# Gate table in DRAM stored and loaded in runs of 1 KB, four expert groups to a load

**Trace summary.** The page is one execution under the profiler, slowest core; times in us unless marked ns, Lnnn a source line. Parts: engine busy times, 40 slices in busy tenths (PEclk is TensorE's granted clock), DMA queues, the critical chain, the costliest instruction groups (busy, mean ns, idle before and its releaser), DMA issues. The chain is left out here.

```text
span 3679.0 us, 37836 instructions
## 1 busy us (share of the span) xinstructions
PE 3285.2 (89%) x12485; PEld 2053.7 (56%) x12485; DVE 2531.3 (69%) x5332; ACT 817.9 (22%) x1825; POOL 1550.4 (42%) x1296
## 2 busy tenths in 40 slices
PE   8999978869988489899999676899999999999995
PEld 6776655546666355555555465455555555555552
DVE  6421965531134698799977698688888888888777
ACT  2221853321111122222222576000000000000000
POOL 0000000000000388778777344466666566656664
PEclk9999988879999699999999677999999999999997
DMA  3122100031211899999999679999999999999995
GB/s 119 48 75 82 30 2 1 1 97 35 64 68 63 284 341 343 348 347 350 351 345 339 218 277 322 370 399 386 394 393 397 396 391 397 392 398 388 403 399 211
DMA packets 390563, 943.99 MB, mean 257 GB/s; under 512 B 30900, under 2 KB 173492, under 8 KB 390408
## 3 DMA queue, kind: packets, MB, share of 16 engines
q0 software_dynamic: 184320, 671.17, 48.0%
q1 hardware_dynamic: 206088, 270.93, 21.2%
HBM read 899.65 MB, written 42.34 MB: 256 GB/s over the span
## 5 line engine op out<-in xcount | busy, mean ns | idle before, releaser
L725 PE MATMUL experts_h_ps<-mix_mix_t,experts_g_build 128*128 128x384 f32 x2048 | 683.5, 487 | 20.8 <-DMA experts_g_build<-gates_by_expert 20.8
L733 PE MATMUL experts_y_ps<-experts_g_build,experts_weighed_e 128*128 128x512 f32 x1536 | 680.2, 592 | 1.0 <-DVE experts_weighed_e L870 1.0
L243 POOL DMA_INDIRECT route_u_rows<-in_u,route_expert x256 | 307.3, 1200 | 788.4 <-DVE route_expert L134 686.0
L662 POOL DMA_INDIRECT experts_u_rows<-in_u,experts_expert_now x384 | 466.6, 1215 | 356.9 <-DVE experts_dots L876 237.5
L662 POOL DMA_INDIRECT experts_v_rows<-in_v,experts_expert_now x384 | 451.2, 1175 | 324.0 <-DVE experts_acc L885 218.6
L725 PEld LDWEIGHTS experts_h_ps<-mix_mix_t,experts_g_build 128*128 128x128 f32 x2048 | 390.1, 191 | 320.7 <-issue 62.1
L876 DVE CUSTOM_DVE_ANT_0 experts_u_rows<-experts_u_rows,experts_x_mid 128x1024 f32<-128x1024 f32 x384 | 461.0, 1222 | 145.0 <-DMA experts_u_rows<-in_u,experts_expert_now 143.1
L885 DVE SCALAR_TENSOR_TENSOR experts_acc<-experts_v_rows,experts_weight,experts_acc 128x1024 f32<-128x1024 f32 x384 | 492.8, 1283 | 86.9 <-DMA experts_v_rows<-in_v,experts_expert_now 64.5
L298 PE MATMUL route_y_ps<-route_v_rows,route_diag 128*128 128x512 f32 x1024 | 460.3, 601 | 31.7 <-DMA route_v_rows<-in_v,route_expert 25.8
L733 PEld LDWEIGHTS experts_y_ps<-experts_g_build,experts_weighed_e 128*128 128x128 f32 x1536 | 291.8, 190 | 341.7 <-issue 306.1
L243 POOL DMA_INDIRECT route_v_rows<-in_v,route_expert x256 | 308.8, 1206 | 84.3 <-issue 63.7
(11 more groups left out here) (302 smaller groups left out, 4105.2 us busy)
## 6 DMA issues: line engine op xcount, KB each, us to landing
experts_g_build<-in_u_t SPq DMA_DIRECT2D x128, 512.0 KB, 7.2
experts_g_build<-in_v SPq DMA_DIRECT2D x128, 512.0 KB, 9.7
gates_by_expert<-experts_g_build SPq DMA_DIRECT2D x6, 4096.0 KB, 33.2
experts_g_build<-gates_by_expert SPq DMA_DIRECT2D x64, 384.0 KB, 8.0
proj_w_raw<-in_w_in SPq DMA_DIRECT2D x6, 2048.0 KB, 7.9
merge_w_raw<-in_w_in SPq DMA_DIRECT2D x16, 512.0 KB
route_w_q<-in_w_q SPq DMA_DIRECT2D x8, 1024.0 KB, 13.0
experts_u_rows<-in_u,experts_expert_now POOLq DMA_INDIRECT x384, 7.9
```

What stands on the lines that cost most here:

```text
L243: nc.gpsimd.indirect_dma_start(rows[:, :], None, table, bass.IndirectOffsetOnAxis(ap=routes["expert"][:, t, at:at + 1], axis=0)).then_inc( ...
L662: nc.gpsimd.indirect_dma_start(rows[q % RING][:, :], None, table, bass.IndirectOffsetOnAxis(ap=expert_now[m][:, s:s + 1], axis=0)).then_in ...
L725: last = nc.tensor.matmul(h_ps[e % 2][:, 0:N_DENSE], u_e(e, k), x1t[:, k, DENSE_START:SEQ], start=(k == 0), stop=(k == KT - 1))
L733: last = nc.tensor.matmul(y_ps[t][c][:, :], weighed_e[e % 2][:, t * P:(t + 1) * P], v_e(e, c), start=False, stop=final)
```

**Timings so far.**

- time, median of 3 (lowest, highest): 3669.08 us (3668.58, 3670.86)
- the profiled execution: time, span: 3680.79 us, 3679.0 us
- PE, DVE, POOL busy: 89%, 69%, 42% of the span
- chain that ended last: PE, DVE, issue, DMA: 36%, 4%, 2%, 1%
- stores of the gate table: 6 of 4096 KB, median 33.2 us from issue to landing
- loads of the gate table: 64 of 384 KB, median 8.0 us from issue to landing
- loads of `u` and of `v` in the dense loop: 128 each of 512 KB, medians 7.2 and 9.7 us

**Computes.**

```python
def block(args):
    xb, eb, gb = args
    act = jax.nn.gelu(jnp.einsum('ted,td->te', u_tab[eb], xb), approximate=False)
    return jnp.einsum('te,ted->td', gb * act, v_tab[eb])
...
x = layer_norm(DN_ALPHA * x + y_peer.astype(x.dtype), ln2_g[l], ln2_b[l])
```

**Modification.** The table in DRAM has rows of four groups (4 x 64 gates, 1 KB) where it had rows of two (512 B). A store writes runs of 1 KB, and a load brings the gates of four groups instead of two (768 KB instead of 384 KB). There are two buffers for the gates, one of each in the two large buffers, where there were three. The gate load has semaphores of its own, for which VectorE waits in `weigh_e`; before, it counted on the semaphore of the even group's operands, for which TensorE waits in `product_h`. It is issued ahead of the operands of the first of its four groups instead of ahead of those of the second of two, and waits for the weighing of the group that used its buffer last. The lines of the loads themselves, of 512 KB each for `u` and `v`, stay.

```diff
--- before.py
+++ after.py
@@ -534,16 +534,16 @@
     flat = [b[:, :, :].rearrange("p a b -> p (a b)") for b in g_build]
     half = STREAMS // 2
     G_AT = half * 2 * D_MODEL
-    GELU_AT = G_AT + 2 * N_DENSE
+    QUAD = 4
+    GELU_AT = G_AT + QUAD * N_DENSE
 
     def part(e, at, width):
         r = e % STREAMS
         start = (r % half) * 2 * D_MODEL + at
         return flat[r // half][:, start:start + width]
 
-    def g_pair(e):
-        start = (G_AT, G_AT, GELU_AT + N_DENSE)[e % STREAMS // 2]
-        return flat[e % STREAMS // 2 % 2][:, start:start + 2 * N_DENSE].rearrange("p (b c) -> p b c", b=G_STORES)
+    def g_quad(j):
+        return flat[j // QUAD % 2][:, G_AT:G_AT + QUAD * N_DENSE].rearrange("p (b c) -> p b c", b=G_STORES)
 
     def u_e(e, k):
         return part(e, k * P, P)
@@ -551,11 +551,11 @@
     def v_e(e, c):
         return part(e, D_MODEL + c * HALF, HALF)
 
-    def g_e(e):
-        return g_pair(e)[:, :, (e % 2) * G_COLS:(e % 2 + 1) * G_COLS]
+    def g_e(j):
+        return g_quad(j)[:, :, (j % QUAD) * G_COLS:(j % QUAD + 1) * G_COLS]
 
     gelu_e = [f[:, GELU_AT:GELU_AT + N_DENSE] for f in flat]
-    assert GELU_AT + 3 * N_DENSE <= N_KEYS * G_COLS
+    assert GELU_AT + N_DENSE <= N_KEYS * G_COLS
     weighed_e = [st.sb(f"weighed_e{r}", [P, N_DENSE]) for r in range(2)]
     zero = st.sb("zero", [P, P])
     norm = LayerNormBuffers(st)
@@ -580,6 +580,7 @@
     g_out = st.sem("g_out")
     g_stored = [st.sem(f"g_stored{r}") for r in range(2)]
     e_in = [st.sem(f"e_in{r}") for r in range(STREAMS)]
+    g_in = [st.sem(f"g_in{r}") for r in range(2)]
     h_done = st.sem("h_done")
     gelu_done = st.sem("gelu_done")
     w_done = st.sem("w_done")
@@ -616,19 +617,19 @@
             g_view = gates_dram.rearrange("(b r i) c -> b i r c", b=G_STORES, i=N_KEYS)
             for b in range(G_STORES):
                 sp.wait_ge(g_out, (b + 1) * STORE_GROUPS)
-                sp.dma_start(g_view[b, :, :, :], g_build[b % 2][:, :, :].rearrange("p (r j) t -> p r (j t)", j=2)).then_inc(g_stored[b % 2], 16)
+                sp.dma_start(g_view[b, :, :, :], g_build[b % 2][:, :, :].rearrange("p (r j) t -> p r (j t)", j=QUAD)).then_inc(g_stored[b % 2], 16)
             for r in range(2):
                 sp.wait_ge(g_stored[r], 16 * G_STORES // 2)
             v_view = dram["v"].rearrange("(i j) d -> i (j d)", j=N_KEYS)
 
-            g_pairs = gates_dram.rearrange("(b r) c -> r b c", b=G_STORES)
+            g_quads = gates_dram.rearrange("(b r) c -> r b c", b=G_STORES)
 
             def load(h, e):
                 j = number(h, e)
                 sp.wait_ge(y_done, j + 1)
-                if e % 2 == 1:
-
-                    sp.dma_start(g_pair(e), g_pairs[bass.ds((j - 1) * (P // 2), P), :, :]).then_inc(e_in[(e - 1) % STREAMS], 16)
+                if j % QUAD == 0:
+                    sp.wait_ge(w_done, max(j - 2, 2))
+                    sp.dma_start(g_quad(j), g_quads[j // QUAD * P:(j // QUAD + 1) * P, :, :]).then_inc(g_in[j // QUAD % 2], 16)
                 sp.dma_start(part(e, 0, D_MODEL), dram["u_t"][bass.ds(j * P, P), :]).then_inc(e_in[e % STREAMS], 16)
                 sp.dma_start(part(e, D_MODEL, D_MODEL), v_view[:, bass.ds(j * D_MODEL, D_MODEL)]).then_inc(e_in[e % STREAMS], 16)
 
@@ -719,7 +720,7 @@
             def product_h(h, e):
                 j = number(h, e)
                 use = (h - 1) * (PER_ROUND // STREAMS) + e // STREAMS + 1
-                pe.wait_ge(e_in[e % STREAMS], use * (48 if e % 2 == 0 else 32))
+                pe.wait_ge(e_in[e % STREAMS], use * 32)
                 pe.wait_ge(gelu_done, j + 1)
                 for k in range(KT):
                     last = nc.tensor.matmul(h_ps[e % 2][:, 0:N_DENSE], u_e(e, k), x1t[:, k, DENSE_START:SEQ],
@@ -867,7 +868,8 @@
                 j = number(h, e)
                 dve.wait_ge(gelu_done, j + 3)
                 dve.wait_ge(y_done, j + STREAMS - 1)
-                v.tensor_tensor(in_blocks(weighed_e[e % 2][:, :]), in_blocks(gelu_e[e % 2]), g_e(e), ALU.mult).then_inc(w_done, 1)
+                dve.wait_ge(g_in[j // QUAD % 2], 16 * (j // (2 * QUAD) + 1))
+                v.tensor_tensor(in_blocks(weighed_e[e % 2][:, :]), in_blocks(gelu_e[e % 2]), g_e(j), ALU.mult).then_inc(w_done, 1)
 
             def dot(h, m, s):
                 q = m * TOPK + s
@@ -2175,7 +2177,7 @@
     x1_rows = nc.dram_tensor("x1_rows", (SEQ, D_MODEL), F32, kind="Internal").ap()
 
     dram["scores"] = nc.dram_tensor("scores_of_late_heads", ((PEER_HEADS - EARLY_HEADS) * MID_TILES, P, 2 * N_KEYS), F32, kind="Internal").ap()
-    gates_dram = nc.dram_tensor("gates_by_expert", (N_DENSE // G_COLS * (N_KEYS // 2) * N_KEYS, 2 * G_COLS), F32, kind="Internal").ap()
+    gates_dram = nc.dram_tensor("gates_by_expert", (N_DENSE // G_COLS * (N_KEYS // 4) * N_KEYS, 4 * G_COLS), F32, kind="Internal").ap()
     out_rows = nc.dram_tensor("out_rows", (SEQ, D_MODEL), F32, kind="ExternalOutput").ap()
     spilled = {name: nc.dram_tensor(f"spilled_{name}", (SEQ, WIDTH), F32, kind="Internal").ap() for name in ("v", "ml_v", "ml_o")}
     spilled.update({name: nc.dram_tensor(f"spilled_{name}", (4 * ML_HEADS, SEQ), F32, kind="Internal").ap() for name in ("gates", "log_gates")})
```

**Estimate beforehand.** It took VectorE to set the pace while the table is built and PE in the dense loop, leaving only the seam: 3669.1 - 3.5 + 0.5 = 3666 us, range 3660.5 to 3670.5.

**Effect.** New time over old: 1.0089, so slower.

The changed kernel takes 3702.76 us (median of 4, 3699.28 to 3710.99) where the kernel before takes 3669.96 us: a ratio of 1.0089, 95% interval 1.0077 to 1.0102, 33 us slower. The profiled execution took 3710.99 us, its span 3709.2 us against 3679.0 us before.

A forecast was written before the change was run, and what follows sets the result against it.

The forecast's parts named there:

- VectorE sets the pace while the table is built: Building the gate table: VectorE busy 36.97 of 37.00 us, so shorter stores count nothing for the first five stores.
- In the dense loop PE never stops: Dense loop over 128 expert groups: PE busy 400.00 of 400.00 us, so fewer, larger load packets can't shorten it.
- The gate loads' wait for the weighing: Dense loop's load queue: gate loads come five groups ahead of use, some 50 us, so the wait should cost nothing.
- The seam: Last store, then first loads, PE idle during the store: 3.5 us off for the store, 0.5 us added for the gate load.
- The forecast of the other side: Store keeps its 19 us, waits delay operands some 2 us at several of 32 loads: about 3678 us; slower chance 0.03.

**Why the prediction was wrong.**

**What made the kernel slower.** The load queue got a second wait, for VectorE's weighing of the group five before, ahead of the gates and operands of every fourth group. In two kernels that differ in that wait alone, each with its gate load cut into two pairs of groups, ahead of the first and the second group of four, it cost 32 us (3681.27 us without it, 3713.45 us with it); the change as a whole cost 33 us. How it costs is read from one stall of the changed kernel: while the load queue waited and no gather was issued either, the DMA engines ran dry (a share of 0.19 over 4 us), and then 1.8 MB came at once ahead of the gathers. VectorE waited for its gathers, did the weighing late, and PE waited 7.1 us for that weighing. The wait was harmful only together with a gate load behind it at the first group of four: put alone into the kernel before, it cost 0.12% (0.01 to 0.22%), and together with the 768 KB moved one group on it cost nothing (ratio 0.9995), where it bound so rarely that it held back 12 us of loads instead of 62. With 384 KB of gates behind it instead of 768 KB, two thirds of the loss stayed where these were half the tokens of four groups (1.0057), and all of it where they were all the tokens of two groups (1.0098, the kernel of 3713.45 us). With only the gates behind it and the operands ahead, a quarter stayed (1.0022). Without the wait, the gate loads at the first and second group cost 5 us (1.0014).

**How the 30 us add up in the profiled executions.** PE ended 30 us later (3666.1 us against 3636.0). The first product began 1.1 us later, the waits of the second product for VectorE grew from 1.0 to 20.6 us, and its matmuls from 680.2 to 687.5 us, as the granted clock fell in a stall. That is 28 of the 30.

**Step by step.**

- VectorE sets the pace while the table is built, so a faster store gives nothing there: held. From the first to the last of the six stores' issues it was 184.0 us before and after, although the median landing fell from 33.2 to 28.0 us.
- In the dense loop PE never stops, so fewer and longer packets can't shorten it: held. With no wait and the 768 KB one group later, the kernel took 0.9995 of the time of before.
- The gate loads' wait for the weighing costs nothing, since they come five groups ahead of their use, some 50 us: this step failed. The wait cost 32 us where it was the only difference. It judged a late load by the operands that PE needs, and for those it was right: what PE waited for was never a `u` or `v` in the loop. It left out that the loads share the DMA engines with the gathers, and that VectorE, which PE waits for, needs those. The DMA engines were full before, at a share of 1.03 and 395 GB/s, and that row was quoted and then set aside because PE was at 100%. One group needs 4.0 MB in 10.3 us by my count (1.05 MB of operands, 0.2 MB of gates, 2.8 MB of gathers), which is 392 GB/s: PE and DMA were both at their limit. The gathers of `u` and of `v` have a ring of six rows each, and VectorE takes a row every 1.9 us (96 rows in 18 groups of 10.3 us), so inside a run of 16 they are some 11.6 us ahead, with 7.9 us from issue to landing: an estimate of 4 us of slack. The trace shows less: in the kernel before, VectorE already waited 182 of 1177 us for gathered rows. The operands are issued four groups, 41 us, ahead of their first product, and `v`, the later of the two, lands in a median of 9.7 us: an estimate of 31 us of slack.
- The seam (last store and first loads) gives 3.5 us and costs 0.5: too large a gain. The store with 1 KB runs took 17.45 us instead of 19.03 (16.75 to 17.91 in the seven other kernels that have it), which is 1.6 us and not 3.5, and the first loads took 1.3 us more and not 0.5. The net was 0.1 us. The rest of the gain was there where no gate load stood ahead of the first operands: in the four kernels of that kind with 1 KB runs, the stretch from the last store's issue to the first product took 21.9 to 22.7 us instead of 25.3. The three of them without a loss in the loop still took 0.9995 to 1.0001 of the time of before; 3 us would be 0.08%, and their intervals of about 0.1% to either side can't show that.
- The forecast of the other side named the late load queue, "2 us at several of the 32 loads", and 3678 us. The hold was there, 62 us over 30 loads, about 2 us at each; and its way to the end was not late operands but late gathers. It was the right place with too small a price (9 us where it was 33) and too small a chance (0.03).

**What stays open.** Why the wait binds so much less one group later. It isn't the group that is waited for. In the timelines, the weighing that this wait is for ended on the mean 1.4 us before the end of the second product that the queue waits for anyway in the kernel before, and 1.9 us after it in the changed kernel, where the weighings of all four groups of four ended late by 1.9 to 2.6 us. With wait and load one group later it ended 1.6 us before, and so did all four, by 1.4 to 2.1 us. So what differs is whether VectorE as a whole runs behind PE. Two things set it back without much loss: the wait alone (1.8 us after, ratio 1.0012), and the pairs at the first and second group with no wait at all (2.3 us after, ratio 1.0014). Only with both did PE lose some 30 us. Why the place of the gate load sets VectorE back was not isolated. That the lateness feeds itself (a late weighing holds a load, which makes a weighing late) fits these numbers, but no run broke that loop by itself. These timelines are of one execution each.

**What to carry to other kernels.**

- A wait in a load queue holds everything behind it. Before adding one, look for a place in the order where a wait that the queue already has implies it: here, one group later the same load needs no wait at all, and the kernel took 0.9995 of the time of before.
- When the DMA share is full and PE is also full, as here at 1.03 and 100%, neither has slack. Then ask of each change how evenly it feeds the DMA engines, not only how many bytes and packets it moves, and price a hold by the streams with the shallowest buffers, not by those with the deepest.
- If the queue must wait for one buffer, issue what doesn't depend on it first: that alone gave back three quarters of this loss.

**What the runs showed of the hardware.**

- A stall of PE costs more than its length. In the stall of 7.1 us the granted clock fell (0.70 over 4 us inside it) and was 0.50, which is 1.2 of 2.4 GHz, over the 4 us in which work began again; the twelve matmuls behind the stall took 8.09 us instead of 5.31.
- The same 4 MB store took 18.9 and 19.0 us with runs of 512 B and 16.8 to 17.9 us with runs of 1 KB, beside the last gathers: 5 to 12% less for half the packets.
- In the dense loop the DMA engines moved 380 to 395 GB/s for the same bytes, by where the gate loads stood and whether they were held. With the wait alone taken away it was 391 GB/s instead of 380.
